# Issuing the two 64-row score groups of differential attention as pairs, and carrying the rotary part of the latent scores as 128 rows

## The diff under test

The scores of both maps of a differential step are issued by one function, matmul by matmul in alternation, once per step and for step n + 1; the latent scores keep their lead of two steps. The product of the query projection with the table is one 128-row operation and is not combined: the key side holds its 32 rotary rows twice (rows 64 to 95 and 96 to 127), and the contraction over 128 rows adds the two groups. `read_out(l, use)` is the semaphore that the operation on the projection's bank counts up; `kr_ready` counts to 2 a layer instead of 1.

```diff
@@ -360,7 +360,7 @@
 
         def q_tile(hd):
 
-            return q_pack[0:QK, (hd + 1) % 2, 0, :], q_pack[0:QK, (hd + 1) % 2, 1, :]
+            return q_pack[:, (hd + 1) % 2, 0, :], q_pack[:, (hd + 1) % 2, 1, :]
 
         def p_slot(i):
...
@@ -577,9 +577,9 @@
                                              ).then_inc(k_hi_made, 1)
                 elif use[0] == "q":
                     hd = int(use[1:])
-                    act.wait_ge(qf_ready, val(qf_ready, l, hd + 1))
+                    act.wait_ge(*read_out(l, use))
                     act.wait_ge(sc_done, val(sc_done, l, 2 * DSTEPS + TT * (hd - 1) if hd else 2 * (DSTEPS - TT)))
-                    nc.scalar.activation(q_tile(hd)[0], tmp_y[0:QK, 0, :], ACT.Copy).then_inc(q_hi_made, 1)
+                    nc.scalar.activation(q_tile(hd)[0], tmp_y[:, 0, :], ACT.Copy).then_inc(q_hi_made, 1)
 
             def pv_out(l, g):
...
@@ -677,15 +677,15 @@
                     if n in (DSTEPS - 4, DSTEPS + 3):
                         for p in (0, 1) if n == DSTEPS - 4 else (2, 3):
 
-                            act.wait_ge(kr_ready, val(kr_ready, l, 1))
+                            act.wait_ge(kr_ready, val(kr_ready, l, 2))
                             act.wait_ge(sc_done, val(sc_done, l, 2 * (DSTEPS - TT)))
                             if p >= 2:
                                 act.wait_ge(misc_done, val(misc_done, l, MISC_AT[f"pv{DIFF_HEADS - 1}"] + 1))
-                            nc.scalar.activation(k_pack[NOPE:QK, p, 0, :], krf[NOPE:QK, :], ACT.Copy
+                            nc.scalar.activation(k_pack[NOPE:P, p, 0, :], krf[NOPE:P, :], ACT.Copy
                                                  ).then_inc(krb_hi_made, 1)
                             if p:
                                 act.wait_ge(krb_lo_made, val(krb_lo_made, l, 1))
-                                nc.scalar.activation(k_pack[NOPE:QK, p, 1, :], k_pack[NOPE:QK, 0, 1, :].bitcast(F32),
+                                nc.scalar.activation(k_pack[NOPE:P, p, 1, :], k_pack[NOPE:P, 0, 1, :].bitcast(F32),
                                                      ACT.Copy).then_inc(krb_copied, 1)
                     for use in ended(n - 1):
                         gen(l, use)
...
@@ -859,12 +859,7 @@
                     dve.wait_ge(d_lo_made, val(d_lo_made, l, 2 * DIFF_HEADS))
                     dve.wait_ge(q_lo_made, val(q_lo_made, l, int(use[1:])))
 
-                    nc.vector.tensor_tensor(tmp_y[0:QK, 0, :], b[0:QK, :], tabq[0:QK, :], ALU.mult)
-                    nc.vector.tensor_tensor(tmp_y[NOPE:QK, 1, :], b[QK:P, :], tabq[QK:P, :], ALU.mult
-                                            ).then_inc(freed(use), 1)
-                    dve.wait_ge(*read_out(l, use))
-                    nc.vector.tensor_tensor(tmp_y[NOPE:QK, 0, :], tmp_y[NOPE:QK, 0, :], tmp_y[NOPE:QK, 1, :], ALU.add
-                                            ).then_inc(qf_ready, 1)
+                    nc.vector.tensor_tensor(tmp_y[:, 0, :], b[:, :], tabq, ALU.mult).then_inc(freed(use), 1)
 
             def gen_low(l, use):
...
@@ -891,7 +886,7 @@
                 elif use[0] == "q":
                     hd = int(use[1:])
                     dve.wait_ge(q_hi_made, val(q_hi_made, l, hd + 1))
-                    nc.vector.tensor_tensor(q_tile(hd)[1], tmp_y[0:QK, 0, :], q_tile(hd)[0].bitcast(F32), ALU.subtract
+                    nc.vector.tensor_tensor(q_tile(hd)[1], tmp_y[:, 0, :], q_tile(hd)[0].bitcast(F32), ALU.subtract
                                             ).then_inc(q_lo_made, 1)
 
             def o_low(l, n, t):
...
@@ -971,6 +966,8 @@
                         link(l, nc.vector.tensor_tensor(krf[0:2 * ROPE, :], krf[0:2 * ROPE, :], ck[0:2 * ROPE, :], ALU.mult))
                         link(l, nc.vector.tensor_copy(ck[0:ROPE, :], krf[ROPE:2 * ROPE, :]))
                         nc.vector.tensor_tensor(krf[NOPE:QK, :], krf[0:ROPE, :], ck[0:ROPE, :], ALU.add
+                                                ).then_inc(kr_ready, 1)
+                        nc.vector.tensor_tensor(krf[QK:P, :], krf[0:ROPE, :], ck[0:ROPE, :], ALU.add
                                                 ).then_inc(kr_ready, 1)
                     split(l, k + RING)
                 for b in range(TT):
...
@@ -1056,8 +1053,8 @@
                         stat_col(l, MISC_AT[f"sub{g}_c"], 2 * DIFF_D, SUBLN_EPS)
                     if n == DSTEPS - 4:
                         dve.wait_ge(krb_hi_made, val(krb_hi_made, l, 1))
-                        nc.vector.tensor_tensor(k_pack[NOPE:QK, 0, 1, :], krf[NOPE:QK, :],
-                                                k_pack[NOPE:QK, 0, 0, :].bitcast(F32), ALU.subtract
+                        nc.vector.tensor_tensor(k_pack[NOPE:P, 0, 1, :], krf[NOPE:P, :],
+                                                k_pack[NOPE:P, 0, 0, :].bitcast(F32), ALU.subtract
                                                 ).then_inc(krb_lo_made, 1)
                     for use in ended(n - 2):
                         if use[0] != "o":
...
@@ -1168,17 +1165,21 @@
                 nc.tensor.matmul(MISC_BANK[:, :], ones[:, :], diag.rearrange("p t c -> p (t c)"), start=True, stop=True
                                  ).then_inc(misc_done, 1)
 
-            def scores_diff(l, n, m):
+            def score_pair(l, n):
 
                 hd, qt = divmod(n, TT)
                 if qt == 0:
                     pe.wait_ge(d_lo_made, val(d_lo_made, l, 2 * hd + 2))
-                e = 2 * n + m
-                pe.wait_ge(sc_free, val(sc_free, l, e - 2))
-                rows = slice(m * DIFF_D, (m + 1) * DIFF_D)
-                three(SC_BANKS[e % 3][:, :],
-                      [((dq_hi[rows, hd, qt * P:(qt + 1) * P], dq_lo[rows, hd, qt * P:(qt + 1) * P]),
-                        tuple(k[rows, :] for k in d_keys(hd)))], True, True).then_inc(sc_done, 1)
+                pe.wait_ge(sc_free, val(sc_free, l, 2 * n - 1))
+                q = slice(qt * P, (qt + 1) * P)
+                k_hi, k_lo = d_keys(hd)
+                for p, (a, b) in enumerate(((dq_hi, k_hi), (dq_hi, k_lo), (dq_lo, k_hi))):
+                    for m in range(2):
+                        rows = slice(m * DIFF_D, (m + 1) * DIFF_D)
+                        mm = nc.tensor.matmul(SC_BANKS[(2 * n + m) % 3][:, :], a[rows, hd, q], b[rows, :],
+                                              start=p == 0, stop=p == 2)
+                        if p == 2:
+                            mm.then_inc(sc_done, 1)
 
             def scores(l, n):
...
@@ -1192,7 +1193,7 @@
                 pe.wait_ge(sc_free, val(sc_free, l, e - 2))
                 three(SC_BANKS[e % 3][:, :],
                       [(tuple(q[:, qt * P:(qt + 1) * P] for q in q_tile(hd)),
-                        (k_pack[0:QK, hd % 4, 0, :], k_pack[0:QK, hd % 4, 1, :]))], True, True).then_inc(sc_done, 1)
+                        (k_pack[:, hd % 4, 0, :], k_pack[:, hd % 4, 1, :]))], True, True).then_inc(sc_done, 1)
 
             def turn(l, n):
...
@@ -1356,15 +1357,10 @@
                     pe.wait_ge(lam_m, 1)
                     nc.tensor.matmul(bank[7][:, 0:DEPTH], ones[0:4, :], lam_s[:, 2:2 + DEPTH], start=True, stop=True
                                      ).then_inc(lam_m, 1)
-                scores_diff(l, 0, 0)
-                scores_diff(l, 0, 1)
-                scores_diff(l, 1, 0)
-                scores_diff(l, 1, 1)
+                score_pair(l, 0)
                 head_sum(l, SECOND_USES[1], range(KD))
                 for n in range(STEPS + 1):
-                    if n + 2 < DSTEPS:
-                        scores_diff(l, n + 2, 0)
-                    elif n + 2 < STEPS:
+                    if DSTEPS < n + 2 < STEPS:
                         scores(l, n + 2)
                     g, r = divmod(n - TT - 2, TT)
                     if r == 3 and 0 <= g < DIFF_HEADS:
...
@@ -1380,12 +1376,14 @@
                             latent_sum(l, use)
                     if n >= STEPS - 1:
                         out_sum(l, OUTM_USES[n - STEPS + 1], range(0, 2))
+                    if n + 1 < DSTEPS:
+                        score_pair(l, n + 1)
                     if r == 0 and g >= 0:
                         values(l, g)
                     if n:
                         turn(l, n - 1)
-                    if n + 2 < DSTEPS:
-                        scores_diff(l, n + 2, 1)
+                    if n + 2 == DSTEPS:
+                        scores(l, n + 2)
                     if r == 1 and 0 <= g < DIFF_HEADS:
                         stat_c(l, MISC_AT[f"sub{g}_c"], tmp_s[:, 1, :])
```

More of the change, by code:

```diff
@@ L281, in trunk @@
         c_ready, c_hi_made, c_lo_made = (counter(n, 2 * KC) for n in ("c_ready", "c_hi_made", "c_lo_made"))
-        kr_half, kr_ready = counter("kr_half", 1), counter("kr_ready", 1)
+        kr_half, kr_ready = counter("kr_half", 1), counter("kr_ready", 2)
         krb_hi_made, krb_lo_made, krb_copied = counter("krb_hi_made", 4), counter("krb_lo_made", 1), counter("krb_copied", 3)
```

(2 more changed lines are left out.)

## The computation

```python
q = (c_q @ w_uq[l]).reshape(b, s, MLA_HEADS, MLA_NOPE + MLA_ROPE)         # 8 heads, 64 + 32
q = jnp.concatenate(
    [q[..., :MLA_NOPE], _rope(q[..., MLA_NOPE:], cos[:, None], sin[:, None])], axis=-1)
k = jnp.concatenate(
    [kv[..., :MLA_NOPE],
     jnp.broadcast_to(k_rope[:, :, None, :], (b, s, MLA_HEADS, MLA_ROPE))], axis=-1)
o_mla = _mla_attention(q, k, kv[..., MLA_NOPE:])      # softmax(q k^T * scale) v
...
# differential attention: 4 heads, two maps (m) of 64 columns each
s = jnp.einsum('bqhmd,bkhmd->bmhqk', qb, k) * scale + bias
p = jax.nn.softmax(s, axis=-1)
w = p[:, 0] - lam * p[:, 1]
o = jnp.einsum('bhqk,bkhd->bqhd', w, v)
```

## The kernel as it stood

| | |
|---|---|
| time, median of 3 | 1298.93 us (1298.62 to 1299.15) |
| profiled execution | 1299.73 us, span 1297.9 us |
| TensorE matmul busy | 1253.6 us, 97% |
| VectorE / ScalarE / GpSimd busy | 834.2 / 515.7 / 89.3 us |
| first layer, 112 to 133 us | TensorE busy 21.00 of 21.00 us, VectorE 16.10, clock 1.00 |
| 133 to 150 us | TensorE 15.30 of 17.00, VectorE 15.68, clock 0.80 |
| 150 to 175 us | TensorE 22.97 of 25.00, VectorE 21.91, clock 1.00 |
| 175 to 205 us | TensorE 24.25 of 30.00, VectorE 22.66, clock 0.89 |
| 205 to 280 us | TensorE 74.20 of 75.00, VectorE 67.94, clock 1.00 |

### One profiled run, no edit

One profiled execution on the slowest core, in us unless ns is written; L12 is line 12 of the kernel. 1 busy time (PEld: TensorE's weight loads), 2 busy tenths in 40 slices (PEclk: granted clock), 3 DMA queues, 4 the chain that ended last, 5 costly groups with the idle time before them and its releaser, 6 DMA issues.

```text
span 1297.9 us, 15337 instructions
## 1 busy us (share of the span) xinstructions
PE 1253.6 (97%) x5675; PEld 1006.1 (78%) x5675; DVE 834.2 (64%) x1385; ACT 515.7 (40%) x848; POOL 89.3 (7%) x125
## 2 busy tenths in 40 slices
PE   5999989999999999999999999899999999999997
PEld 4877667778888888888888766587878888888886
DVE  5568878976845554555656688798675555555554
ACT  5245656654422222222333456666532222222223
POOL 0001212210000000000000012222000000000000
PEclk8999898999999999999999989999999999999999
DMA  5431100122433333333314210002233333333321
GB/s 167 113 81 57 33 1 17 34 81 65 131 97 97 97 97 98 98 98 97 97 54 114 58 53 13 17 17 66 84 88 105 98 97 97 97 98 97 97 82 65
DMA packets 142300, 102.39 MB, mean 79 GB/s; under 512 B 5346, under 2 KB 138516, under 8 KB 142228
## 3 DMA queue, kind: packets, MB, share of 16 engines
q1 hardware_dynamic: 142000, 101.40, 26.4%
q10 hardware_dynamic: 100, 0.03, 0.0%
q0 software_dynamic: 128, 0.00, 0.0%
HBM read 99.32 MB, written 2.10 MB: 78 GB/s over the span
## 4 chain that ended last, share of the span: by engine, by line
PE 59%; issue 28%; DVE 8%; ACT 2%; DMA 1%; POOL 1%; SPq 0%; POOLq 0%; DVEq 0%; ACTq 0%
PE bank L1145 54%; PE bank L1206 2%; PE bank L1227 2%; DVE pt_lo L837 2%; DVE nmx L824 1%; PE bank L1159 1%; ACT pt_hi L550 1%; DMA stage<-in_w_in 1%; DVE w_lo L767 1%; PE bank L1168 1%; PE bank L1321 1%; DVE k_pack L888 1%; DVE e_t L817 0%; DVE diag L788 0%; POOL rs L475 0%
## 5 line engine op out<-in xcount | busy, mean ns | idle before, releaser
L520 ACT ACTIVATE w_hi<-stage 128x1024 fp32r<-128x1024 f32 (+2 forms) x198 | 196.9, 1000 | 493.3 <-PE bank L1145 450.8
L1145 PE MATMUL bank<-u_hi,w_hi 128*128 128x512 f32 x768 | 305.9, 398 | 7.3 <-DVE u_lo L935 5.6
L1145 PE MATMUL bank<-u_hi,w_lo 128*128 128x512 f32 x768 | 300.0, 391 | 0.0
L1145 PE MATMUL bank<-u_lo,w_hi 128*128 128x512 f32 x768 | 299.9, 390 | 0.0
L767 DVE TENSOR_TENSOR w_lo<-stage,w_hi 128x1024 fp32r<-128x1024 f32 (+2 forms) x192 | 225.0, 1177 | 56.7 <-ACT w_hi L520 56.4
L1145 PE MATMUL bank<-hid_hi,w_hi 128*128 128x512 f32 x512 | 199.2, 389 | 0.0
L1145 PE MATMUL bank<-hid_lo,w_hi 128*128 128x512 f32 x512 | 199.2, 389 | 0.0
L1145 PE MATMUL bank<-hid_hi,w_lo 128*128 128x512 f32 x512 | 199.2, 389 | 0.0
L1145 PEld LDWEIGHTS bank<-u_hi,w_hi 128*128 128x128 f32 x768 | 144.7, 188 | 46.2 <-issue 17.5
L1115 DVE TENSOR_TENSOR h<-h,bank 128x512 f32<-128x512 f32 x128 | 87.7, 687 | 136.1 <-PE bank L1145 136.1
L1145 PEld LDWEIGHTS bank<-u_hi,w_lo 128*128 128x128 f32 x768 | 144.7, 188 | 30.9
(11 more groups left out here) (174 smaller groups left out, 1522.9 us busy)
## 6 DMA issues: line engine op xcount, KB each, us to landing
stage<-in_w_up SPq DMA_DIRECT2D x64, 512.0 KB, 4.0
stage<-in_w_down SPq DMA_DIRECT2D x64, 512.0 KB, 3.4
stage<-in_w_in SPq DMA_DIRECT2D x32, 512.0 KB, 3.9
stage<-in_w_out SPq DMA_DIRECT2D x16, 512.0 KB, 3.4
xin<-in_x SPq DMA_DIRECT2D x4, 512.0 KB, 5.7
stage<-in_w_ukv SPq DMA_DIRECT2D x4, 512.0 KB, 3.2
out<-yout SPq DMA_DIRECT2D x4, 512.0 KB, 3.6
stage<-in_w_uq SPq DMA_DIRECT2D x4, 384.0 KB, 3.0
```

Of the source, the lines that this page charges most:

```text
L520: last = nc.scalar.activation(hi(w_hi, s)[:, :, d:d + n], st(r)[:, :, f:f + n], ACT.Copy)
L1145: mm = nc.tensor.matmul(acc, a, b, start=first and t == 0 and m == 0, stop=last and t == len(terms) - 1 and m == 2)
```

## On the chip

The kernel needs nearly the same time, 0.42% less.

| | before | after |
|---|---|---|
| median | 1299.18 us (1298.40 to 1301.02, 10 runs) | 1294.49 us (1291.09 to 1296.74, 10 runs) |
| ratio | | 0.9958, 95% interval 0.9950 to 0.9966 |
| profiled execution | 1299.73 us, span 1297.9 | 1292.04 us, span 1290.2 |

The kernel became 4.7 us faster. The execution in the profile is one of the three quickest of the ten (1291.09, 1291.41, 1292.04; the others lie between 1293.74 and 1296.74), so its rows show more gain than the median has.

What follows compares the result with a forecast made beforehand. TensorE was taken to set the pace in the latent stage, VectorE between 133 and 205 us. Terms of 4 + 5.5 + 3 = 12.5 us gave about 1286.5 us; predicted 1287, 8 times in 10 between 1279 and 1295.

Steps and rivals of the forecast that it cites:

- 4 us for the pairing: Differential steps: about eight score groups a layer parted by waits gain; half lies where TensorE sets the pace, 2 us a layer.
- 5.5 for full-height latent scores: Latent stage: three 96-row matmuls take 0.78 us, three full-height ones 0.69; 64 such threes give 5 to 6 us.
- 3 for VectorE's relief: Latent heads: VectorE loses 1.4 us per head; two or three heads a layer between 148 and 205 us give 1.5 us.
- Pairing gives less than it seems: Differential scores: two 64-row groups already overlap where adjacent in the queue, 0.90 us for both; only parted groups gain.
- the way to 1303 us: Filler-poor steps: TensorE waits for VectorE's score read, idles near 2 us and clocks low; this eats the gain.
- further low-clock stretches: Filler-poor steps with the shorter lead: TensorE falls to the low clock once or twice more a layer.
- the 0.09 us: Latent scores: 0.78 us for three 96-row matmuls against 0.69 for full-height ones, taken as the price of changing tile height.
- 74.2 of 75 us: Latent stage: TensorE's busy time, taken to mean that TensorE sets the pace there.
- The low-clock stretch that was to shrink: Attention stages: with VectorE's relief, one stretch of TensorE at low clock may shrink; no size given.

## Looking back

### Why the prediction missed: the direction was right, but one term was empty, one was cancelled and one undersized

The time was forecast at 1287 us (1279 to 1295), 12 us faster; measured were 1294.49 us, 4.7 us faster (ratio 0.9958). Direction right, size too large by a factor of 2.5. Of the sum of three terms, 4 us for the pairing, 5.5 for full-height latent scores and 3 for VectorE's relief, the runs gave 0, 0 and 5.9. The step that failed by most is the 5.5 us, then the 4 us with no price for the shorter lead; that 1294.49 lies just inside the range is owed to the range's width and to the third term, which was too small. The main cause of the measured gain is VectorE's relief: the 128-row rotary contraction alone took 1293.69 us, and with the same 128-row matmuls but two 32-row VectorE operations a head kept it took 1299.87 us, against 1299.64 before.

- **"Pairing gives less than it seems", since both row groups already run side by side.** Right. A pair took 0.90 us before and after, and also when the three matmuls of one map were issued before the three of the other (1293.73 us in all). The Trainium skill, "TensorE: Matmul & The Clock Gate", section "Part 3: Packing small matmuls — row/col tiling", says that matmuls in distinct row groups run concurrently; the trace agrees, with 0.90 us for six as for three.
- **4 us for pairing groups that stood alone, at no cost from the shorter lead.** This step failed. The first differential values product did come 2.3 us earlier a layer. But the issue of pairs one step ahead, alone, took 1300.29 us against 1299.64: nothing left. With scores behind a filler whose bank VectorE frees late, TensorE's waits between 112 and 175 us grew from 3.7 to 9.1 us, and VectorE, which sets the pace there, in turn waited 2.62 us for scores: from 1.9 us ahead of the kernel before it fell 0.8 us behind. With the old lead restored from step 9 on, the kernel took 1296.42 us against 1299.87. I had named the right danger (the shorter lead in filler-poor steps) as the way to 1303 us, but left its price out of the sum. It was about as large as the gain. The further low-clock stretches that I named with it did not add up: the granted clock over the attention stages was 0.97 in the first layer (91 to 280 us) and 0.96 in the second (723 to 912) with the pairing alone, and 0.96 and 0.97 before.
- **5.5 us for full-height latent scores.** This step failed too, and it was the largest term: worth zero. Three matmuls of 96 rows and three of 128 both take 0.78 us, and with 128 rows but VectorE's work kept the kernel took 1299.87 us. I compared three matmuls that follow transposes with three in the midst of a projection, and put the 0.09 us down to the height. The fair comparison was in reach: a first matmul behind transposes takes 0.31 us to the next at full height too (130.00 to 130.31 in the changed kernel). The same page of the Trainium skill, section "Why this matters for your kernels", says that one matmul of 32 rows takes as long as one of 128; the trace agrees for 96 rows against 128, with a mean of 428 and 423 ns.
- **3 us for VectorE's relief, from the heads prepared before 205 us.** The mechanism was right, the term undersized: 5.9 us. With only the first three heads relieved the kernel took 1297.37 us against 1299.87, about 2.5 us, close to the 3 forecast for them; the rest of the 5.9, about 3.4 us, came from the five later heads, where I had counted nothing because TensorE was busy for 74.2 of 75 us. Late work of VectorE showed there as a later start behind a score group (1.01 us in place of 0.78) and gaps of 0.4 us, small enough to pass in a table of busy shares. The low-clock stretch that was to shrink did not: with the rotary contraction alone the granted clock was 0.80 from 133 to 150 us and 0.89 from 175 to 205 us, as before.

What stays open: the pairing added nothing to the rotary contraction in the median (1294.49 with both, 1293.69 without the pairing), though in the profiled execution the last head came 0.4 us a layer earlier. The two intervals overlap, so whether it costs or is neutral in company was not settled. Nor was it parted whether the relief works by VectorE's 1.4 us a head, by the earlier handover to ScalarE or by the bank that comes free earlier.

### What to carry to other kernels

Before pricing a difference between two matmul groups, compare groups with the same predecessor; what stands ahead of the first one can make the whole difference. When issue order changes, write down for each step what stands in the queue ahead of the scores: a filler that waits for a buffer of the slower engine turns a lead of one step into a mutual wait. And an engine that is not the limit on average can still pace single steps: removing a burst from it paid 5.9 us where TensorE was busy 97% of the time.

### What the runs showed that I had not expected

- The order of matmuls between row groups did not matter. With three matmuls of rows 0 to 63 issued before three of rows 64 to 127, the profile lists both first ones from 125.97 us, both second ones from 126.30 and both third ones from 126.54 (the x2 of a row joins records that follow each other in time). The same page of the Trainium skill, Part 3, section "The mechanism", says that matmuls start strictly in the order of issue; the starts in this trace, and the 0.90 us for all six, say otherwise for two independent row groups, and the measurement decides.
- The changed kernel scatters more than its parts: 1291.09 to 1296.74 us in ten runs, while the rotary contraction alone stayed within 1293.19 to 1294.25 in five. Its quickest run is 2.1 us quicker than that kernel's quickest, and its slowest 2.5 us slower than that kernel's slowest. The changed kernel with unalternated pairs came out near 1291 three times and near 1296.5 three times, and in its one profiled execution the third differential values product stood at 75.2 us in layer 1 and 76.8 in layer 2. The same code thus took two paths. In layer 2 TensorE waited 2.07 us for a row maximum (at 771.37 us) where in layer 1 it waited 0.47 us (at 144.78). What chooses between the paths was not tried, and neither kernel was profiled in an execution near 1296.5 us.
- A low-clock stretch behind the longest wait cost 1.2 us, but the wait did not always bring it. After TensorE stood for 2.98 us in the changed kernel, the next matmuls soon ran at 0.63 us instead of 0.39, and the granted clock from 150 to 175 us was 0.93. With unalternated pairs it stood for 2.97 us at the same place, the matmuls behind it stayed at 0.39 and 0.40 us, and the clock was 1.00. From the filler to the values product it took 6.57 us in the first kernel and 5.37 in the second:

```profile
161.41 0.50 PE L1142 MATMUL bank<-w_hi,c_hi 128*128 128x512 f32 x1 [2.98 <-DVE k_pack L883]
...
162.96 0.63 PE L1142 MATMUL bank<-w_hi,c_lo 128*128 128x512 f32 x1
...
167.98 0.47 PE L1142 MATMUL bank<-pt_hi,dv_hi 128*128 128x512 f32 x1 [1.04 <-DVE tmp_s L1047]
```

```profile
161.45 0.50 PE L1142 MATMUL bank<-w_hi,c_hi 128*128 128x512 f32 x1 [2.97 <-DVE k_pack L883]
...
166.82 0.48 PE L1142 MATMUL bank<-pt_hi,dv_hi 128*128 128x512 f32 x1 [1.05 <-DVE tmp_s L1047]
```

With the pairing alone the clock from 150 to 175 us was 0.93 as well, against 1.00 before, but 0.91 against 0.80 from 133 to 150 us and 0.94 against 0.89 from 175 to 205 us. So in this layer the shorter lead moved the low clock rather than adding to it.
